# Keys and values of the memory computed inside the first feed-forward, on eight NeuronCores

## The chip, the cores and the metric

One Trainium2 chip, eight NeuronCores, one program on all of them. Each core owns 64 of the 512 tokens. Nothing is exchanged between the cores: the first feed-forward and the keys and values of the self attention are computed for all 512 tokens on every core, the rest for the core's own 64. The metric is the device time of one execution, in microseconds (us), on the slowest core.

## What is computed

```
h = x + 0.5 * SwiGLU_1(RMSNorm(x))                   # 1024 -> 2 x 2816 -> 1024, 512 tokens
p = RMSNorm(h) @ W_in  -> q | k | v | fourier | gate_f | gate_a
y = (sigmoid(gate_f) * (Fourier(f) @ W_fb) + sigmoid(gate_a) * (GQA(q, k, v) @ W_ab)) @ W_out
h = h + y
k_mem = RMSNorm(mem) @ W_ck ; v_mem = RMSNorm(mem) @ W_cv     # mem: 256 x 1024, 4 heads of 64
h = h + softmax(RMSNorm(h) @ W_cq @ k_mem^T / 8) @ v_mem @ W_co
h = h + 0.5 * SwiGLU_2(RMSNorm(h)) ; out = RMSNorm_final(h)
```

`k_mem` and `v_mem` depend on the memory alone, so they can be computed at any time before the cross attention. All inputs are f32.

## The kernel before

**Weights.** All weights come as one stream of 105 chunks of up to 128 x 2048 f32 (1024 KB), loaded in order by SyncE's queue (L390 to L412). `places` (L131) gives each chunk a buffer: six in a ring, and further ones that become free late in the program and hold something else before ("landing places", with their conditions in `SLOT_FREE`, L332). A load waits until the chunk that held its buffer before is used (`chunk_used`, a counter that TensorE raises after the last product of a chunk), or until its landing place is free. The queue issues strictly in order: a load that waits holds up all behind it.

**Split products.** In the first feed-forward, in k, v and the Fourier projection, and for the memory, a product is made of three matmuls (`product`, L352): high x high, high x low, low x high. ScalarE copies a chunk's high part into one of four places `w_hi` (`hi_through`, L516), VectorE writes the rest over the raw chunk (`lo_through`, L865). The place of a high part is the chunk's number among the split chunks modulo 4; from the chunk `k` on the count starts again at 0, modulo 2 (L151). A copy waits until the chunk that held its place before is used. TensorE waits for the low part (`lo_ready`). Everywhere else the chunk is streamed as the moving operand against 64 stationary columns, in plain f32 ("units", L324 to L360).

**Order.** There is no planner: each engine has its list of instructions, written out by hand, and runs it in order. In the first feed-forward (L937 on VectorE, L566 on ScalarE, L1289 on TensorE) there are 11 pairs of chunks, gate and up, six in the first half and five in the second, each half followed by four pairs of down chunks. For pair `j`, TensorE multiplies gate into `ps_a` and up into `ps_b`; VectorE does, in this order,

```
gate_t <- ps_a * row_factor     # after gate's products
lo_through(c + 2)               # low part of the next gate chunk
up_t <- ps_b * row_factor       # after up's products
up_t <- up_t * silu_t
lo_through(c + 3)               # low part of the next up chunk
ff_lo <- up_t - ff_hi
```

and ScalarE the high parts, silu and `ff_hi` beside it.

**The memory.** It is loaded twice by ScalarE's queue: `mem_early` (L593) after the first feed-forward, of which GpSimd makes the sums of squares (L452 to L456), and `mem` (L747) late in the self attention, which GpSimd scales by gain and row factor and splits into `mem_hi` and `mem_lo` (L487 to L499). The squares stand on GpSimd's list ahead of the rotary embedding of k and q (L459 to L472), whose results release the scores. The keys are two half chunks, `ck0` ahead of W_out and `ck1` behind it (`memory_keys`, L1523), the values one chunk `cv` (`memory_values`, L1536); their products stand between the steps of the cross attention: `ck0` ahead of the second half of the attention branch's combine, `ck1` and a part of `cv` around the projection `cq`, the rest of `cv` while scores and softmax run.

**The end.** From the cross attention on every chunk is used once, 64 tokens wide: W_cq, W_co, 22 chunks of the second feed-forward and 13 of its down projection.

Of the kernel before, what the change touches and what calls it, by code (L numbers as in the profile page):

```python
# [49 lines left out]
HALF_SPLIT = (6, 5)  # L50
DOWN_PAIRS = D_TILES // 2
# [49 lines left out]
_chunks("ck0", (D_TILES, P))  # L101

# [4 lines left out]
_chunks("ck1", (D_TILES, P))  # L107
_unit("cq", [(0, 0, 4, 0, COLS, 0), (0, 4, 4, 0, COLS, 4)], [(D_TILES, COLS)], D_TILES)
_chunks("cv", (D_TILES, COLS))
# [21 lines left out]
def places(count, extra):  # L131
# [3 lines left out]
    for c in range(N_CHUNKS):  # L135
# [10 lines left out]
SLOT, BEFORE = places(RING, {FIRST["gf0"]: 3, FIRST["yf0"]: 1, FIRST["ck0"]: 2, FIRST["out"] + 3: 2,  # L146
                             FIRST["cq"]: 1, FIRST["ffn2_0"] + 13: 4})
# [9 lines left out]
def encoder_block(nc, xT, memT, stream, gains, head_gains, rope, channel_dft, position_dft, identity,  # L157
                  pair_identity, outT):
    with ExitStack() as ctx:
# [5 lines left out]
        def sem(name):  # L165
# [14 lines left out]
                 "own_newton", "cross_neg_max", "cross_sum", "cross_inv", "head_gain"]  # L180
        small = {n: at(n, [P, 8], SM + 2 + i / 32) for i, n in enumerate(names)}
        token_factor, own_factor, neg_max, row_sum, row_inv = (small[n] for n in names[:5])
        own_neg_half, own_rsq, own_newton, cross_neg_max, cross_sum, cross_inv, head_gain = \
# [9 lines left out]
        newton = at("newton", [P, TOKENS], T + 2)  # L193
        neg_half = at("neg_half", [P, TOKENS], T + 4)
        rsq = at("rsq", [P, TOKENS], T + 6)
        pool_sum = at("pool_sum", [P, TOKENS], T)
        squares = [at(f"squares{b}", [P, TOKENS], T + 8 + 2 * b) for b in range(2)]

        gate_t = at("gate_t", [P, 2, TOKENS], T)
        silu_t = at("silu_t", [P, 2, TOKENS], T + 4)  # L200
        up_t = at("up_t", [P, 2, TOKENS], T + 8)
# [5 lines left out]
        ff_lo = at("ff_lo", [P, 12, TOKENS], F + 24, F32R)  # L207
        pool_square = at("pool_square", [P, TOKENS], F + 18)
        ch_raw = at("ch_raw", [P, 2 * P], F + 20)
        dft_raw = at("dft_raw", [P, TOKEN_TILES, 2 * OWN], F + 22)  # L210
# [3 lines left out]
        head_b = at("head_b", [P, 3, TOKENS], T)  # L214
        head_c = at("head_c", [P, 3, TOKENS], T + 6)
# [13 lines left out]
        o_own = at("o_own", [P, D_TILES, OWN], T + 8)  # L229
# [11 lines left out]
        mem = at("mem", [P, D_TILES, MEM_LEN], X)  # L241
        mem_lo = at("mem_lo", [P, D_TILES, MEM_LEN], X, F32R)
        mem_hi = at("mem_hi", [P, D_TILES, MEM_LEN], X + 8, F32R)
# [4 lines left out]
        mem_early = at("mem_early", [P, D_TILES, MEM_LEN], F + 32)  # L248
        mem_sq = at("mem_sq", [P, D_TILES, MEM_LEN], F + 40)
        mem_neg_half = at("mem_neg_half", [P, MEM_LEN], F + 41)  # L250
        mem_newton = at("mem_newton", [P, MEM_LEN], F + 42)
        mem_rsq = at("mem_rsq", [P, MEM_LEN], 98.5)

        memory_k = at("memory_k", [P, 2, MEM_LEN], 4)
        memory_v = at("memory_v", [P, 2, N_CROSS, HEAD_DIM], F + 16)
# [6 lines left out]
        silu_own = [at(f"silu_own{b}", [P, 2, OWN], T + 11 + .5 * b) for b in range(2)]  # L262
# [5 lines left out]
        raw_kib = [*(16 + 8 * b for b in range(RING)), F + 24, hi_kib[2], hi_kib[3], F + 8, X + 16, 8, F + 32, F + 40, F,  # L268
                   X, X + 8, hi_kib[0], hi_kib[1]]
# [7 lines left out]
        mem_stat_bank = ps_d[:, 1, 0:MEM_LEN]  # L277
# [8 lines left out]
        def turned_bank(u):  # L286
# [9 lines left out]
            "gains_loaded", "consts_loaded", "tables_loaded", "rope_loaded", "mem_loaded", "stored",  # L296
# [23 lines left out]
            "mem_early_loaded", "mem_squared", "mem_sum", "mem_gained", "mem_stat", "mem_neg_half", "mem_root",  # L320
            "mem_newton", "mem_factor", "mem_normed", "mem_hi", "mem_lo",
# [97 lines left out]
        def _(pool):  # L419
# [21 lines left out]

            pool.wait_ge(S["h_new"], 2 * D_TILES)
# [6 lines left out]


            pool.wait_ge(S["mem_early_loaded"], 16)
            tt(mem_sq[:, :, :], mem_early[:, :, :], mem_early[:, :, :], ALU.mult).then_inc(S["mem_squared"], 1)  # L452
            for n, half in enumerate((4, 2, 1)):
                pool.wait_ge(S["mem_squared"], n + 1)
                tt(mem_sq[:, 0:half, :], mem_sq[:, 0:half, :], mem_sq[:, half:2 * half, :], ALU.add)\
                    .then_inc(S["mem_squared" if half > 1 else "mem_sum"], 1)  # L456
# [18 lines left out]


            pool.wait_ge(S["q_zero"], 1)
            pool.wait_ge(S["mem_root"], 1)
            tt(mem_newton[:, :], mem_rsq[:, :], mem_rsq[:, :], ALU.mult).then_inc(S["mem_newton"], 1)
# [33 lines left out]
        def _(act):  # L513
# [52 lines left out]
            for half in range(2):  # L566
                for j in HALF_PAIRS[half]:
# [1150 lines left out]
```

## Time and profile before

| | |
|---|---|
| median of 3 runs (lowest, highest) | 615.14 us (614.46, 616.87) |
| the profiled execution: its time, span of its slowest core (2) | 616.61 us, 614.8 us |
| spans of the eight cores | 607.0 to 614.8 us |
| busy: TensorE, its weight loads, VectorE, ScalarE, GpSimd | 95%, 74%, 42%, 29%, 10% |
| moved by DMA | 106.63 MB, mean 173 GB/s |

In the page of the profile the span is cut into 40 slices of 15.4 us; a digit is the busy share of a slice in tenths, and `PEclk` the clock that was granted to TensorE, in tenths of 2.4 GHz:

```profile
PE   3899999999999999999999999996999998899996
PEclk9999999999999999999999999997999998899999
DMA  8951323122333321312113336983819999999993
```

The first feed-forward ends near slice 24, the self attention reaches to slice 31, the cross attention to slice 34. TensorE is busy nearly throughout; what "busy" hides (a stage's limit, a short wait) is read from narrower views.

### The profile page before, as it was taken

How to read it: one execution, taken by the hardware profiler on the slowest of the kernel's cores; microseconds unless marked ns; L12 is line 12 of the kernel's file. 1: busy time of each engine (PE TensorE's matmuls, PEld its weight loads, DVE VectorE, ACT ScalarE, POOL GpSimd, SP SyncE). 2: the span in 40 equal slices, each digit the busy share in tenths (PEclk: the TensorE clock that was granted, in tenths of full speed). 3: DMA queues.
4: the chain of work that ended last, by engine and by line, in shares of the span. 5: the costliest groups of instructions: out<-in, count | busy, mean ns of one | idle time of the engine just before them, and what ended most of it. 6: DMA issues, size and time to landing. Idle time of an engine off the chain costs nothing.

```text
span 614.8 us, 7172 instructions; the slowest of 8 cores (607.0 to 614.8 us)
## 1 busy us (share of the span) xinstructions
PE 584.5 (95%) x3082; PEld 452.9 (74%) x3082; DVE 255.8 (42%) x283; ACT 181.1 (29%) x224; POOL 60.4 (10%) x47
## 2 busy tenths in 40 slices
PE   3899999999999999999999999996999998899996
PEld 2688888888888888888888888575895467766632
DVE  4863535254333224425336534588643223212201
ACT  3642313223112112313115323535534332300010
POOL 4100000000000000000000001098003800000000
PEclk9999999999999999999999999997999998899999
DMA  8951323122333321312113336983819999999993
GB/s 205 322 190 69 136 70 102 52 65 90 102 138 111 113 118 69 138 43 85 44 58 113 138 136 196 323 306 101 286 57 261 291 277 345 340 337 313 330 337 129
DMA packets 17888, 106.63 MB, mean 173 GB/s; under 512 B 2368, under 2 KB 2880, under 8 KB 7360
## 3 DMA queue, kind: packets, MB, share of 16 engines
q1 hardware_dynamic: 16992, 103.39, 51.9%
q10 hardware_dynamic: 864, 2.78, 1.5%
q8 instruction: 24, 0.39, 0.3%
q14 instruction: 8, 0.07, 0.0%
HBM read 105.90 MB, written 0.26 MB: 173 GB/s over the span
## 4 chain that ended last, share of the span: by engine, by line
PE 86%; DMA 6%; DVE 4%; ACT 1%; SPq 1%; issue 1%; DVEq 0%; ACTq 0%
PE ps_b L1337 13%; PE ps_a L354 9%; PE ps_a L356 9%; PE ps_a L355 9%; PE ps_b L354 7%; PE ps_b L356 7%; PE ps_b L355 6%; DMA raw<-stream 6%; PE ps_d L356 4%; PE ps_d L354 4%; PE ps_d L355 4%; PE ps_d L1357 3%; PE ps_c L356 3%; PE ps_c L354 3%; PE ps_c L355 3%; DVE w_lo L860 1%
## 5 line engine op out<-in xcount | busy, mean ns | idle before, releaser
L860 DVE TENSOR_TENSOR w_lo<-raw,w_hi 128x2048 fp32r<-128x2048 f32 (+4 forms) x48 | 92.2, 1930 | 12.7 <-ACT w_hi L529 12.7
L529 ACT ACTIVATE w_hi<-raw 128x2048 fp32r<-128x2048 f32 (+4 forms) x48 | 75.7, 1585 | 52.6 <-PE ps_d L356 24.5
L354 PE MATMUL ps_a<-x_hi,w_hi 128*128 128x512 f32 x192 | 76.3, 397 | 11.3 <-DVE x_lo L877 11.3
L355 PE MATMUL ps_a<-x_lo,w_hi 128*128 128x512 f32 x192 | 75.7, 394 | 0.0
L356 PE MATMUL ps_a<-x_hi,w_lo 128*128 128x512 f32 x192 | 75.5, 393 | 0.0
L354 PE MATMUL ps_b<-x_hi,w_hi 128*128 128x512 f32 x176 | 69.0, 392 | 0.5 <-DVE w_lo L860 0.5
L355 PE MATMUL ps_b<-x_lo,w_hi 128*128 128x512 f32 x176 | 68.5, 389 | 0.0
L356 PE MATMUL ps_b<-x_hi,w_lo 128*128 128x512 f32 x176 | 68.5, 389 | 0.0
L1337 PE MATMUL ps_b<-raw,scaled 128*64 128x256 f32 (+1 forms) x400 | 51.9, 409 | 0.0
L354 PEld LDWEIGHTS ps_a<-x_hi,w_hi 128*128 128x128 f32 x192 | 36.6, 191 | 19.5 <-issue 11.9
L860 DVE TENSOR_TENSOR up_t<-ps_b,row_factor 128x1024 f32<-128x1024 f32 x11 | 13.5, 1225 | 76.5 <-PE ps_b L356 76.5
L355 PEld LDWEIGHTS ps_a<-x_lo,w_hi 128*128 128x128 f32 x192 | 36.6, 191 | 7.9 <-issue 0.2
L356 PEld LDWEIGHTS ps_a<-x_hi,w_lo 128*128 128x128 f32 x192 | 36.6, 191 | 7.7
L1337 PEld LDWEIGHTS ps_b<-raw,scaled 128*64 128x64 f32 x400 | 30.6, 140 | 14.4 <-issue 4.0
L529 ACT ACTIVATE ff_hi<-up_t 128x1024 fp32r<-128x1024 f32 x11 | 11.7, 1063 | 94.0 <-DVE up_t L860 94.0
L354 PEld LDWEIGHTS ps_b<-x_hi,w_hi 128*128 128x128 f32 x176 | 33.0, 188 | 7.9 <-DVE w_lo L860 0.9
L355 PEld LDWEIGHTS ps_b<-x_lo,w_hi 128*128 128x128 f32 x176 | 33.0, 188 | 7.1 <-issue 0.2
L356 PEld LDWEIGHTS ps_b<-x_hi,w_lo 128*128 128x128 f32 x176 | 33.0, 188 | 6.9
L443 POOL COPY h_own<-h 128x512 f32<-128x512 f32 x1 | 1.1, 1064 | 357.0 <-DVE h L971 357.0
L571 ACT ACTIVATE silu_t<-gate_t 128x1024 f32<-128x1024 f32 x11 | 11.7, 1061 | 81.8 <-DVE gate_t L860 81.8
L860 DVE TENSOR_TENSOR gate_t<-ps_a,row_factor 128x1024 f32<-128x1024 f32 x11 | 13.5, 1225 | 52.0 <-PE ps_a L356 51.9
L1357 PEld LDWEIGHTS ps_d<-pair_ident,unit_sb 128*128 128x128 f32 x220 | 27.0, 193 | 10.9 <-issue 8.7
(212 smaller groups left out, 960.7 us busy)
## 6 DMA issues: line engine op xcount, KB each, us to landing
raw<-stream SPq DMA_DIRECT2D x80, 1024.0 KB, 16.9
raw<-stream SPq DMA_DIRECT2D x8, 768.0 KB, 4.9
raw<-stream SPq DMA_DIRECT2D x8, 640.0 KB, 4.2
raw<-stream SPq DMA_DIRECT2D x8, 512.0 KB, 24.5
h<-xT SPq DMA_DIRECT2D x4, 512.0 KB, 10.8
raw<-stream SPq DMA_DIRECT2D x4, 256.0 KB, 9.2
mem_early<-memT ACTq DMA_DIRECT2D x1, 1024.0 KB, 19.9
mem<-memT ACTq DMA_DIRECT2D x1, 1024.0 KB, 10.6
```

The source lines that it names most:

```text
L354: nc.tensor.matmul(out, a[0], b[0], start=start, stop=False)
L355: nc.tensor.matmul(out, a[0], b[1], start=False, stop=False)
L356: return nc.tensor.matmul(out, a[1], b[0], start=False, stop=stop)
L443: nc.gpsimd.tensor_copy(h_own[:, :, :], h[:, :, 0:OWN]).then_inc(S["h_own_kept"], 1)
L529: return nc.scalar.activation(out, in_, ACT.Copy, scale=scale)
L571: nc.scalar.activation(silu_t[:, :, :], gate_t[:, :, :], ACT.Silu).then_inc(S["silu"], 1)
L860: return nc.vector.tensor_tensor(out, a, b, op)
L1337: last = nc.tensor.matmul(unit_bank(u)[(LOW, HIGH)[k % 2], col0:col0 + width], stack[:, k, :], raw[SLOT[c]][:, s], start=k < 2, stop=k >= ...
L1357: last = nc.tensor.matmul(turned_bank(u)[:, i * OWN:(i + 1) * OWN], unit_sb[u % 2][:, i * P:(i + 1) * P], pair_ident[:, :], start=True, st ...
```

## The change

- ck, cv and the memory itself become three split chunks of the stream, behind pair 2 of the first feed-forward (`MEM_AFTER = 2`). The memory is loaded once, as the stream's 9th chunk; its high part is copied with the gain g_mem (eight copies 256 wide), its low part made by eight operations 256 wide.
- GpSimd squares and sums the memory from that chunk. TensorE runs `memory()` after pair 2: the sum over the partitions, the products of keys into `ps_c[:, 0]` and of values into `ps_c[:, 1]`, and two transposes of the row factor. The row factor isn't applied ahead of the products any more but to their result: VectorE multiplies the keys by it and, after the transposes, the values by a column of it. ScalarE loads the table of the reciprocal root and then silu's again within pair 2.
- The loads `mem_early` and `mem`, GpSimd's scaling and splitting of the memory, `memory_keys`, `memory_values` and ScalarE's copies of their results go.
- The buffers freed by this (16 KB of `mem`, others) become landing places: three in X, free once `f1` is used, and two of the places of high parts. W_out and W_cq (five chunks) land in them, W_co and the first two chunks of the second feed-forward in others that were there before.
- silu is written over `gate_t`; `memory_k` and `memory_v` get `silu_t`'s room. Some small buffers move.
- On TensorE the four pieces of W_out and the combine of the attention branch are ordered anew, since no keys stand between them.

```
 for _h in range(2):
     for _j in HALF_PAIRS[_h]:
         _chunks(f"gate_up1_{_j}", (D_TILES, COLS), (D_TILES, COLS))
+        if _j == MEM_AFTER:
+            _chunks("ck", (D_TILES, COLS))
+            _chunks("cv", (D_TILES, COLS))
+            _chunks("mem", (D_TILES, COLS))
...
-SLOT, BEFORE = places(RING, {FIRST["gf0"]: 3, FIRST["yf0"]: 1, FIRST["ck0"]: 2, FIRST["out"] + 3: 2,
-                             FIRST["cq"]: 1, FIRST["ffn2_0"] + 13: 4})
+SLOT, BEFORE = places(RING, {FIRST["gf0"]: 3, FIRST["yf0"]: 1, FIRST["out"]: 5, FIRST["co0"]: 1,
+                             FIRST["co1"]: 2, FIRST["ffn2_0"] + 1: 1})
...
+        X_FREE = ("chunk_used", FIRST["f1"] + 1)
         SLOT_FREE = dict(zip(range(RING, len(raw)), (
             ("chunk_used", FIRST["k"]), ("chunk_used", HI_LAST[2] + 1), ("chunk_used", HI_LAST[3] + 1),
-            ("q_lo", 2), ("chunk_used", FIRST["f1"] + 1), ("scores", N_HEADS // 2), ("z_full", 1), ("z_full", 1),
-            ("pv", N_KV), ("chunk_used", FIRST["cv"] + 1), ("chunk_used", FIRST["cv"] + 1),
-            ("chunk_used", HI_LAST[0] + 1), ("chunk_used", HI_LAST[1] + 1))))
+            ("q_lo", 2), X_FREE, X_FREE, X_FREE, ("chunk_used", HI_LAST[0] + 1), ("chunk_used", HI_LAST[1] + 1),
+            ("scores", N_HEADS // 2), ("z_full", 1), ("z_full", 1), ("pv", N_KV))))
...
 # ScalarE, pair j
                     hi_through(c + 3)
...
+                    if j == MEM_AFTER:
+                        hi_through(FIRST["mem"])
                     act.wait_ge(S["product"], j + 1)
...
                     copy(ff_hi[:, two, :], up_t[:, :, :]).then_inc(S["ff_hi"], 1)
+                    if j == MEM_AFTER:
+                        act.preload_act_table(ACT.Abs_reciprocal_sqrt)
+                        act.wait_ge(S["mem_neg_half"], 1)
+                        nc.scalar.activation(mem_rsq[:, :], mem_neg_half[:, :], ACT.Abs_reciprocal_sqrt, scale=-2.0)\
+                            .then_inc(S["mem_root"], 1)
+                        act.preload_act_table(ACT.Silu)
+                        hi_through(FIRST["mem"] + 2)
...
 # VectorE, pair j
-                    tt(up_t[:, :, :], up_t[:, :, :], silu_t[:, :, :], ALU.mult).then_inc(S["product"], 1)
+                    tt(up_t[:, :, :], up_t[:, :, :], gate_t[:, :, :], ALU.mult).then_inc(S["product"], 1)
                     lo_through(c + 3)
...
+                    if j == MEM_AFTER:
+                        lo_through(FIRST["mem"])
                     dve.wait_ge(S["ff_hi"], j + 1)
...
                     minus(ff_lo[:, two, :], up_t[:, :, :], ff_hi[:, two, :]).then_inc(S["ff_lo"], 1)
+                    if j == MEM_AFTER:
+                        dve.wait_ge(S["mem_stat"], 1)
+                        half_mean(mem_neg_half[:, :], mem_stat_bank, D_MODEL).then_inc(S["mem_neg_half"], 1)
+                        dve.wait_ge(S["mem_neg_half"], 1)
+                        refine(mem_rsq[:, :], mem_rsq[:, :], mem_neg_half[:, :], mem_newton[:, :], S["mem_root"],
+                               S["mem_newton"], S["mem_factor"], 0)
+                        dve.wait_ge(S["mem_factor"], 1)
+                        lo_through(FIRST["mem"] + 1)
+                        dve.wait_ge(S["chunk_used"], FIRST["ck"] + 1)
+                        tt(memory_k[:, :, :], ps_c[:, 0, :].rearrange("p (m t) -> p m t", t=MEM_LEN),
+                           wide(mem_rsq[:, :]), ALU.mult).then_inc(S["memory_k"], 1)
+                        lo_through(FIRST["mem"] + 2)
...
 # TensorE
+            def memory():
+
+                pe.wait_ge(S["mem_sum"], 1)
+                nc.tensor.matmul(mem_stat_bank, ones[:, :], mem_sq[:, 0, :], start=True, stop=True)\
+                    .then_inc(S["mem_stat"], 1)
+                ck, cv, c = FIRST["ck"], FIRST["cv"], FIRST["mem"]
+                pe.wait_ge(*lo_ready(c))
+                for m in range(2):
+                    for k in range(D_TILES):
+                        last = product(ps_c[:, 0, m * MEM_LEN:(m + 1) * MEM_LEN], weight(ck, k, m), columns(c, k),
+                                       k == 0, k == D_TILES - 1)
+                last.then_inc(S["chunk_used"], 1)
...
                         project(ps_b, c + 1)
+                    if j == MEM_AFTER:
+                        memory()
+                if half == 0:
+                    pe.wait_ge(S["memory_k"], 1)
+                    pe.wait_ge(S["memory_v"], 2)
...
-            memory_keys(0, range(D_TILES))
+            piece(U["out0"], 0, [("merged", 1, 0)])
             combine(U["ya1"])
-            for i in range(2):
-                piece(U["out0"], i, [("merged", 1, 0), ("merged", 2, 4)])
-                piece(U["out1"], i)
+            piece(U["out1"], 0)
+            piece(U["out0"], 1, [("merged", 2, 4)])
+            piece(U["out1"], 1)
```

## Rows read from the trace of the kernel before

**Rows 1.** Chain of waits: shares by engine; its last load (start us, us, what).
```profile
PE 86%; DMA 6%; DVE 4%; ACT 1%; SPq 1%; issue 1%; DVEq 0%; ACTq 0%
...
579.62 25.70 DMA raw<-stream
```

**Rows 2.** Stretches: us, busy us of PE, PEld, DVE, ACT, POOL; clock; DMA; GB/s.
```profile
40.00:390.00 350.00, 350.00 (x1544) 287.42 (x1542) 144.86 (x118) 91.80 (x78) 2.44 (x2) 1.00 0.31 104
417.50:424.20 6.70, 3.28 (x15) 3.31 (x16) 6.64 (x5) 4.18 (x8) 6.56 (x4) 0.50 0.29 87
513.00:516.30 3.30, 2.96 (x14) 2.96 (x15) 0.28 (x1) 0.00 (x0) 0.00 (x0) 0.50 1.02 335
530.10:533.40 3.30, 3.30 (x18) 2.82 (x15) 0.00 (x0) 0.00 (x0) 0.00 (x0) 0.50 1.00 353
450.20:459.50 9.30, 9.30 (x77) 9.08 (x76) 4.65 (x10) 3.79 (x10) 0.00 (x0) 1.00 0.00 0
459.60:605.30 145.70, 138.66 (x962) 87.93 (x960) 32.29 (x71) 33.98 (x65) 18.50 (x15) 0.98 0.97 311
```

**Rows 3.** Timeline of TensorE at its two gaps: start us, us, what, idle before.
```profile
420.92 0.55 PE L354 MATMUL ps_a<-w_hi,x_hi 128*128 128x256 f32 x1 [6.18 <-DVE w_lo L860]
...
513.34 0.58 PE L354 MATMUL ps_a<-w_hi,mem_hi 128*128 128x256 f32 x1 [2.69 <-DVE w_lo L860]
```

**Rows 4.** Waits for weights in the units: us in total, times, longest us.
```profile
PEld ps_b L1337 <- DMA raw<-stream: 4.2, 5, 1.4
...
PE ps_b L1337 <- DMA raw<-stream: 2.0, 2, 1.5
```

**Rows 5.** Timeline of TensorE: the fourth and the last matmul of the first keys.
```profile
492.01 0.28 PE L354 MATMUL ps_a<-mem_hi,w_hi 128*128 128x256 f32 x1
...
494.40 0.28 PE L356 MATMUL ps_a<-mem_hi,w_lo 128*128 128x256 f32 x1
```

**Rows 6.** Timeline of VectorE at the end of pair 2.
```profile
81.07 1.23 DVE L860 TENSOR_TENSOR up_t<-ps_b,row_factor 128x1024 f32<-128x1024 f32 x1 [7.46 <-PE ps_b L356]
82.40 1.23 DVE L860 TENSOR_TENSOR up_t<-up_t,silu_t 128x1024 f32<-128x1024 f32 x1
83.54 2.29 DVE L860 TENSOR_TENSOR w_lo<-raw,w_hi 128x2048 fp32r<-128x2048 f32 x1
85.75 1.22 DVE L860 TENSOR_TENSOR ff_lo<-up_t,ff_hi 128x1024 fp32r<-128x1024 f32 x1
```

**Rows 7.** Timeline of VectorE: two operations 256 wide from PSUM.
```profile
460.43 0.88 DVE L1015 SCALAR_TENSOR_TENSOR f_lo<-ps_a,token_factor,f_hi 128x256 fp32r<-128x256 f32 x2 [2.26 <-ACT f_hi L529]
```

**Rows 8.** Timelines of ScalarE and VectorE around the chunk k.
```profile
368.09 1.92 ACT L529 ACTIVATE w_hi<-raw 128x2048 fp32r<-128x2048 f32 x1 [4.89 <-PE ps_d L356]
...
374.83 0.69 DVE L971 SCALAR_TENSOR_TENSOR h<-ps_d,h 128x512 f32<-128x512 f32 x1 [1.90 <-PE ps_d L356]
```

**Rows 9.** Timelines from 400 to 430 us: GpSimd, VectorE, TensorE.
```profile
402.57 6.30 POOL L421 TENSOR_TENSOR mem_sq<-mem_sq 128x1024 f32<-128x1024 f32 x3
408.82 2.39 POOL L421 TENSOR_TENSOR head_b<-head_a,rope_cos 128x1024 f32<-128x1024 f32 x1
...
403.61 3.29 DVE L995 SCALAR_TENSOR_TENSOR head_a<-kq,head_gain,head_b 128x1024 f32<-128x1024 f32 x1
...
426.79 2.16 DVE L860 TENSOR_TENSOR q_lo<-kq,q_hi 64x512 fp32r<-64x512 f32 x2 [0.67 <-ACT q_hi L529]
...
429.21 0.47 PE L1453 MATMUL ps_c<-k_both,q_hi 128*128 128x512 f32 x1
```

**Rows 10.** Timelines in the cross attention: scores, scaling, transposes.
```profile
518.10 1.03 PE L1581 MATMUL ps_c<-memory_k,memory_q 128*128 128x256 f32 x4
...
521.14 0.62 DVE L1202 TENSOR_SCALAR c_probs<-c_probs,cross_inv 128x256 f32<-128x256 f32 x2
...
521.84 0.60 PE L1588 MATMUL ps_a<-ident,c_probs 128*128 128x128 f32 x4
```

**Rows 11.** Timeline of SyncE's queue: the load that ends the still stretch.
```profile
459.55 0.33 SPq L397 DMA_DIRECT2D raw<-stream  x1
```

More of the change, by code:

```diff
@@ L439, in _ @@
                     tt(pool_sum[:, :], pool_sum[:, :], pool_square[:, :], ALU.add).then_inc(S["pool_summed"], 1)
+            c = FIRST["mem"]
+            mem = raw[SLOT[c]][:, :].rearrange("p (k t) -> p k t", t=MEM_LEN)
+            pool.wait_ge(raw_loaded[SLOT[c]], 16 * (USE[c] - (SLOT[c] == 0)))
+            pool.wait_ge(S["n_summed"], SUM_STEPS[1])
+            tt(mem_sq[:, :, :], mem, mem, ALU.mult).then_inc(S["mem_squared"], 1)
+            for n, half in enumerate((4, 2, 1)):
+                pool.wait_ge(S["mem_squared"], n + 1)
+                tt(mem_sq[:, 0:half, :], mem_sq[:, 0:half, :], mem_sq[:, half:2 * half, :], ALU.add)\
+                    .then_inc(S["mem_squared" if half > 1 else "mem_sum"], 1)
             pool.wait_ge(S["h_new"], 2 * D_TILES)
@@ L871, in lo_through @@
                     dve.wait_ge(S["hi_made"], NTH_SPLIT[n] + 1)
-                    minus(w_lo[SLOT[n]][:, 0:cols], raw[SLOT[n]][:, 0:cols], w_hi[HI_SLOT[n]][:, 0:cols])\
-                        .then_inc(S["lo_made"], 1)
+                    if n == FIRST["mem"]:
+                        dve.wait_ge(S["mem_squared"], 1)
+                        for k in range(D_TILES):
+                            s = slice(k * COLS, (k + 1) * COLS)
+                            last = nc.vector.scalar_tensor_tensor(
+                                w_lo[SLOT[n]][:, s], raw[SLOT[n]][:, s], gain[:, G_MEM, k:k + 1],
+                                bits(w_hi[HI_SLOT[n]][:, s]), ALU.mult, ALU.subtract)
+                        last.then_inc(S["lo_made"], 1)
+                    else:
+                        minus(w_lo[SLOT[n]][:, 0:cols], raw[SLOT[n]][:, 0:cols], w_hi[HI_SLOT[n]][:, 0:cols])\
+                            .then_inc(S["lo_made"], 1)
             def low(d, n, gain_row):
@@ L1286, in project_new @@
                         sum_rows(1)
+            def memory():
[4 more added lines that the diff above has]
+                pe.wait_ge(*lo_ready(c))
+                for m in range(2):
+                    for k in range(D_TILES):
+                        last = product(ps_c[:, 0, m * MEM_LEN:(m + 1) * MEM_LEN], weight(ck, k, m), columns(c, k),
+                                       k == 0, k == D_TILES - 1)
+                last.then_inc(S["chunk_used"], 1)
+                for m in range(2):
+                    for k in range(D_TILES):
+                        last = product(ps_c[:, 1, m * COLS:(m + 1) * COLS], weight(c, k, m), columns(cv, k),
+                                       k == 0, k == D_TILES - 1)
+                last.then_inc(S["chunk_used"], 2)
+                pe.wait_ge(S["mem_factor"], 1)
+                pe.wait_ge(S["consts_loaded"], 48)
+                for m in range(2):
+                    last = nc.tensor.transpose(mem_turn_bank[:, m * P:(m + 1) * P], mem_rsq[:, m * P:(m + 1) * P],
+                                               ident[:, :])
+                last.then_inc(S["mem_turned"], 1)
             pe.wait_ge(S["consts_set"], 4)
@@ L1412, in _ @@
             half_by_token("v", 1, S["v_full"])
-            pe.wait_ge(S["mem_sum"], 1)
-            nc.tensor.matmul(mem_stat_bank, ones[:, :], mem_sq[:, 0, :], start=True, stop=True).then_inc(S["mem_stat"], 1)
             def position_transform():
@@ L1631, in weight_stream, with gate_up @@
     q, k, v, f, gate_f, gate_a = (w_in[:, s:e] for s, e in zip(edges[:-1], edges[1:]))
-    def gate_up(gate, up, pairs):
+    (ck,), (cv,) = column_chunks(a["w_ck"][0]), column_chunks(a["w_cv"][0])
+    mem = feature_tiles(a["mem"][0]).reshape(P, -1)
+    def gate_up(gate, up, pairs, first):
         gate, up = column_chunks(gate), column_chunks(up)
-        return [c for j in pairs for c in (gate[j], up[j])]
+        return [c for j in pairs for c in (gate[j], up[j], *((ck, cv, mem) if first and j == MEM_AFTER else ()))]
     def blocks(w):
```

184 lines of the change are left out of this document (55 added, 129 removed).

## The prediction

> **What bounds the kernel now.** I read the views from coarse to fine. The chain of waits comes first: 86% of the span is TensorE's own work and 6% are waits for weights, at the start and at the end [rows 1]. The table of stretches says where this holds: from 40 to 390 us TensorE is busy all the time at the full clock while the DMA engines are a third used; from 450 to 459 us they move nothing; from 459.6 to 605.3 us they are 97% busy, at 311 GB/s [rows 2]. So there are three regimes: a first part in which TensorE's columns are the time, a middle with one gap of 6.18 us, and a last part in which TensorE (busy 138.66 of 145.7 us) and the loads run neck and neck. TensorE's timeline has a second gap of 2.69 us in the cross attention [rows 3], and at the end waits for weights of 2.0 us in its multiplies and 4.2 us in its weight loads [rows 4]; these overlap, so they lie between 2.0 and 6.2 us. The last load lands at 579.62 + 25.70 = 605.32 us, 26 us after its issue [rows 1]: a deep queue, not a late issue.
>
> **Part 1: the products move into the first feed-forward (+11.5 there).** Keys and values take 96 products before and after (2 halves x 8 tiles x 3 products, twice). From the fourth to the last product of `memory_keys(0)`, 20 products take 494.40 - 492.01 = 2.39 us, 0.12 us each [rows 5]. 96 x 0.12 = 11.5 us. In the first feed-forward nothing on TensorE is idle that they could fill, so they are added whole, and two transposes cost about 0.3 us.
>
> **Part 2: what `memory()` waits for (+8.0, +1.6).** TensorE calls `memory()` right after the "up" product of pair 2, at 81.07 us, and there it waits for the low part of `mem`. On VectorE this low part stands behind four things: the copy `up_t`, which can't start before that same "up" product ends; the product with silu; the low part of `cv` (`lo_through(c + 3)`, which was that of the next "up" chunk); and then eight operations 256 wide. The first three run from 81.07 to 85.75 us, where the next operation of VectorE begins today [rows 6]. For the eight I have two neighbours: two operations 256 wide from PSUM take 0.88 us [rows 7], 0.44 each, and one 1024 wide from SBUF takes 1.23 us [rows 6], 0.31 for a quarter; I take 0.41, since a short one carries its fixed part, 3.3 us in all (2.5 to 3.5). TensorE stands still for 85.75 + 3.3 - 81.07 = 8.0 us. ScalarE is no part of it: its copies of `cv` and `mem` need the chunks of pairs 1 and 2 used and end before 81 us. The memory's load, its squares and their three sums on GpSimd (the sums take 6.30 us [rows 9]) lie under pairs 1 and 2, four products of 48 matmuls, 48 x 0.227 = 10.9 us each, and the one matmul that sums them lies in the stall.
> What the stall does to the clock is read from the two gaps there are: in the gap of 6.18 us the granted clock was 0.50 (1.2 of 2.4 GHz) from 417.5 to 424.2, so 3.3 us beyond the restart at 420.92, and after the gap of 2.69 us it was 0.50 to 516.3, 3.0 us beyond the restart at 513.34 [rows 2, 3]. Half of some 3.2 us is lost: 1.6 us.
> By the Trainium skill ("TensorE: Matmul & The Clock Gate", "HAM oscillation — how this bites in real kernels") bursts of matmuls that are shorter than the waits between them drop to the low clock again and again; for the two long gaps this agrees with the rows, and for the cross attention left bare it is rival 3.
> Part 2 has a rear side: the next chunks' low parts come after it on VectorE. The low part of `gate_3` would be done some 8 us after `mem`'s (low part of ff 1.22, half mean, three refining steps, beside them two table loads and a high part on ScalarE, then a low part of 2.29 [rows 6]); the 11.5 us of products cover it. If that cover failed, the rest would be added to the stall.
>
> **Part 3: keys of the self attention get a busy place (+4.3, +1.5).** The high parts rotate over four places, and `k` starts again at place 0. Before, 38 chunks stood ahead, and place 0 was last held by the chunk one before the end of the feed-forward: ScalarE's copy for `k` waited for it, started at 368.09 and took 1.92 us, and the low part followed with 2.29 as in [rows 6], all under the last down chunk, which ends at 374.83 us [rows 8]. With three more split chunks 41 stand ahead, and 40 mod 4 is 0: place 0 is now held by the last down chunk itself. So the copy starts at 374.83, not at 368.09, and TensorE waits 1.92 + 2.29 and the steps between, 4.3 us. Behind this wait stand on ScalarE the last two `high` and squares, on VectorE the last two updates of `h` and their low parts and sums, some 4 us more; the six tiles of `k` that are ready take 6 x 6 products of 350 / 1544 = 0.227 us [rows 2], 8.2 us, and cover that. The gap is longer than that of 2.69 us, so the clock falls here too: 1.5 us.
>
> **Part 4: GpSimd and VectorE are relieved in the middle (-4.5).** Today GpSimd squares and adds the memory until 408.87 us and begins the rotation only at 408.82; beside it a VectorE operation 1024 wide with both inputs in SBUF takes 3.29 us [rows 9] where one without company takes 1.23 [rows 6]. Without this, `head_b` and `head_a` end at about 404.2 instead of 406.9, the rotation begins there (4.6 us earlier), the second chain follows at 407.0 when ScalarE has its squares, and the normed queries come some 4.4 us earlier. The low part of `f0`, which ends TensorE's gap at 420.92, moves to 416.1, and `q_lo`, which ends at 428.95 and releases the scores at 429.21 [rows 9], to 424.6. What is late next is `q_lo` itself: TensorE then has f0 and a combine done 1.7 us before it. Gain 4.5 us; bounds 2 (only GpSimd's late start counts) and 6.2 (the whole gap).
>
> **Part 5: cross attention and tail (-11).** On TensorE's side 11.5 us of products go, with the wait of 2.69 us for the low part of `cv` and the 1.6 us of low clock behind it: -15.8. What they covered becomes bare: about 0.8 us until the row factor of `cq`, 0.8 us until `memory_q`, and from the end of the scores (518.10 + 1.03) to the transposes at 521.84, 2.7 us, which VectorE's scaling (ended at 521.14 + 0.62 = 521.76) sets, not the products [rows 10]. That is +4.3, and I add 1.5 for one more fall of the clock: -10.0. With the weights in time at the end another 3.0 us go: -13.0.
> On the loads' side the new landing places don't open earlier: the queue of loads stands still before the chunk issued at 459.55 us [rows 11], which waits for `f1` to be used, as it will after the change, and the new places X open at that moment too. So the busy stretch starts at the same point of the work, and only its bytes shrink: ck, cv and the second load of the memory, 3 x 1.049 MB, at 0.311 MB per us [rows 2]: -10.1. The memory's load no longer stands among the first ones, which can give some 2 us more. TensorE (-13.0) then waits for the loads (-10.1 to -12): I take -11, bounds -8 and -16.
>
> **Sum.** 11.5 + 0.3 + 8.0 + 1.6 + 4.3 + 1.5 - 4.5 - 11 = +11.7 us. It is made in the profiled execution: 616.61 us with a span of 614.8. That one lies 1.5 us over the median of the runs, 615.14; the difference carried over gives 615.1 + 11.7 = 626.8, so 627.
>
> **Rivals.**
> 1. It gets faster: the low parts of `cv` and `mem` are ready before `memory()` begins, and `k` doesn't wait. For it: VectorE is idle for 7.46 us just before 81.07 [rows 6], more than the 2.29 + 3.3 us needed, and both high parts are made by then. It decides from the point where these two operations stand ahead of `up_t` on VectorE. Against it: in the diff they stand behind it. Time: +11.8 - 4.5 - 13.0 = -5.7, 609.4 us. Chance 0.04.
> 2. Only the stall in `memory()` is there, `k` finds its place free: 626.8 - 5.8 = 621 us. Against it stands the count of the chunks. Chance 0.07.
> 3. The bare cross attention stays at the low clock: TensorE's work from `cq` to the last combine there is some 9 us, about half of it would be paid again, and the tail then gains 6 to 7 instead of 11: 631 us. For it: after three short gaps the clock was 0.50 from 530.1 to 533.4 already [rows 2]. Chance 0.09.
> 4. The gains are all at their far bounds (6.2 and 16) and the clock stays up in the new gaps: 11.8 + 8.0 + 4.3 - 22.2 = +1.9, 617 us, no difference that can be told. Chance 0.04.
> 5. The new places do nothing at all for the loads and the tail keeps its waits: part 5 gives 8, 630 us. It lies in the forecast's own range, 621 to 632.
>
> **Numbers.** The forecast with rival 5 holds 0.76. Range 619 to 632: below it lie rivals 1 and 4, above it some of rival 3. 0.5% is 3.1 us, about what can be told from no change. Faster 0.04, within it 0.05 (rival 4 and the edge of rival 2), slower 0.91.
>
> **What would show it.** On TensorE a gap of 8 us ended by VectorE's `w_lo` just ahead of the first product into ps_c, near 89 us, and one of 4.3 us ahead of `k`, with the clock at 0.50 around both; pair 3 some 21 us late; in the middle a gap of 1 to 2 us instead of 6.18; in the cross attention no product of `mem`, but gaps before `cq`'s combine and the transposes; ffn2 some 11 us later than before, the end too. A first gap under 3 us, or `k` without one, proves the step wrong that it stands for; a busy stretch of loads that starts before `f1` is used would overturn part 5.

## The result and the profile after

The changed kernel takes 633.7 us (runs of 633.30 and 634.09), the kernel before 615.37 (median of 4, 614.46 to 616.87). The ratio is 1.0291, 95% interval 1.0263 to 1.0320: slower by 18 us, where 627 (619 to 632) was predicted. In some runs of these kernels the cores of one die or of both ran at a lower clock for a long stretch; these runs are left out of every time in this document.

The profiled execution took 634.09 us, with spans of 625.5 to 632.3 us. Core 2 is the slowest, as before. The chain of waits, by engine, answers to [rows 1]:

```profile
PE 90%; DVE 4%; DMA 2%; issue 1%; ACT 1%; SPq 1%; DVEq 0%; ACTq 0%
```

The 6% of waits for weights have become 2%. TensorE's own share rose from 86 to 90%, of a longer span. The question is which of its work got longer. TensorE's timeline, the instructions that stood idle before (start us, us, operation, idle before and what ended it), answers to [rows 3]:

```profile
90.80 0.58 PE L351 MATMUL ps_c<-w_hi,w_hi 128*128 128x256 f32 x1 [7.58 <-DVE w_lo L847]
...
403.73 0.47 PE L351 MATMUL ps_a<-x_hi,w_hi 128*128 128x512 f32 x1 [4.43 <-issue]
...
447.58 0.36 PE L351 MATMUL ps_a<-w_hi,x_hi 128*128 128x256 f32 x1 [2.50 <-DVE w_lo L831]
...
532.00 0.66 PE L1380 MATMUL ps_d<-pair_ident,unit_sb 128*128 128x64 f32 x4 [0.96 <-ACT unit_sb L510]
533.36 1.55 PE L1571 MATMUL ps_c<-memory_k,memory_q 128*128 128x256 f32 x4 [0.70 <-DVE memory_q L1186]
537.33 1.12 PE L1577 MATMUL ps_a<-ident,c_probs 128*128 128x128 f32 x4 [2.42 <-DVE c_probs L1196]
539.23 1.97 PE L1584 MATMUL ps_d<-c_pt,memory_v 128*64 128x64 f32 x16 [0.78 <-DVE c_pt L1199]
541.94 3.68 PE L1360 MATMUL ps_b<-raw,co_own 128*64 128x512 f32 x8 [0.74 <-ACT co_own L510]
```

These are, in order, the stall in `memory()` (8.0 was said), the wait for `k` (4.3), the rest of the middle's gap (6.18 before, 1 to 2 said), and the small waits of the bare cross attention, the last two of which had been there before the change. The gaps lie where they were expected and within half a us of the size. What is wrong stands in the second column: the scores take 1.55 us against 1.03 before, the transposes 1.12 against 0.60 [rows 10]. The table of stretches (us; busy us and count of PE, PEld, DVE, ACT, POOL; granted clock; DMA; GB/s) says why, and answers to [rows 2]:

```profile
86.90:96.90 10.00, 6.10 (x28) 6.11 (x29) 7.50 (x15) 4.47 (x4) 0.00 (x0) 0.50 0.01 3
404.30:407.50 3.20, 3.20 (x9) 2.53 (x8) 3.01 (x5) 3.18 (x5) 0.67 (x2) 0.50 0.98 317
534.00:554.30 20.30, 16.35 (x80) 11.73 (x80) 3.87 (x9) 4.87 (x11) 0.00 (x0) 0.50 1.01 338
554.40:620.00 65.60, 65.60 (x505) 40.79 (x504) 12.13 (x29) 6.84 (x16) 0.00 (x0) 1.00 0.92 310
486.10:617.70 131.60, 125.92 (x842) 77.58 (x842) 27.67 (x68) 28.92 (x59) 1.58 (x2) 0.92 0.96 320
```

Besides the middle, where it did so before as well, TensorE works at 0.50, 1.2 of 2.4 GHz, in three further places. The longest lies in the cross attention: 20.3 us, in which it is busy for 16.35 and loses half of them, 8.2 us. Before, the two low stretches there held 2.96 + 3.30 us of its work [rows 2], a loss of 3.1. On the other cores that stretch is 10.2 us (core 7) or 13.7 (the six others).

Where the time went can be read from the moments at which a chunk was used, each against the same moment before. The slowest core is core 2; the median core's column is the median of the eight cores' moments after the change, less that median before. A step alone runs from the moment in the row above; for the median it is taken from the eight cores' own steps, so these do not add up to that column exactly.

| later than before, us | slowest core | median core | step alone (slowest, median) | predicted |
|---|---|---|---|---|
| up of pair 2 | +1.75 | +0.8 | +1.75, +0.8 | 0 |
| gate of pair 3 | +24.5 | +23.0 | +22.75, +22.3 | +21.4 |
| k | +30.8 | +29.7 | +6.3, +6.3 | +5.8 |
| f1 | +26.5 | +26.1 | -4.3, -3.3 | -4.5 |
| end of the second feed-forward's chunks | +20.5 | +17.3 | -6.0, -7.6 | -10.0 |
| last chunk | +17.5 | +16.1 | -3.1, -1.8 | -1.0 (loads in TensorE's place) |

### The profile page after: what moved, and what is told of

The parts are those of the page before. It is cut to its first block, busy times and chain, and to the rows that moved or that the text cites. A ratio compares the mean times of both kernels' runs of the same rounds, so it can differ in the third digit from the quotient of the medians.

```text
span 632.3 us, 7176 instructions; the slowest of 8 cores (625.5 to 632.3 us)
## 1 busy us (share of the span) xinstructions
PE 593.2 (94%) x3084; PEld 459.4 (73%) x3084; DVE 257.1 (41%) x297; ACT 185.7 (29%) x230; POOL 38.2 (6%) x30
## 4 chain that ended last, share of the span: by engine, by line
PE 90%; DVE 4%; DMA 2%; issue 1%; ACT 1%; SPq 1%; DVEq 0%; ACTq 0%
PE ps_b L1360 16%; PE ps_a L351 8%; PE ps_a L353 8%; PE ps_a L352 8%; PE ps_b L351 6%; PE ps_b L353 6%; PE ps_b L352 6%; PE ps_d L1380 4%; PE ps_c L351 4%; PE ps_c L353 4%; PE ps_c L352 4%; PE ps_d L353 3%; PE ps_d L352 3%; PE ps_d L351 3%; DMA raw<-stream 2%
## 5 line engine op out<-in xcount | busy, mean ns | idle before, releaser
L831 DVE TENSOR_TENSOR w_lo<-raw,w_hi 128x2048 fp32r<-128x2048 f32 (+3 forms) x47 | 92.5, 1977 | 23.6 <-ACT w_hi L510 23.6
L510 ACT ACTIVATE w_hi<-raw 128x2048 fp32r<-128x2048 f32 (+3 forms) x47 | 75.5, 1615 | 67.8 <-PE ps_d L353 31.3
L351 PE MATMUL ps_a<-x_hi,w_hi 128*128 128x512 f32 x192 | 77.1, 401 | 16.8 <-DVE x_lo L857 12.4
L510 ACT ACTIVATE ff_hi<-up_t 128x1024 fp32r<-128x1024 f32 x11 | 11.7, 1063 | 90.8 <-DVE up_t L831 90.8
L552 ACT ACTIVATE gate_t<-gate_t 128x1024 f32<-128x1024 f32 x11 | 11.7, 1062 | 85.5 <-DVE gate_t L831 85.5
L353 PE MATMUL ps_c<-ff_hi,w_lo 128*128 128x512 f32 x88 | 34.2, 389 | 0.0
```

The lines of the kernel that those rows point to most:

```text
L351: nc.tensor.matmul(out, a[0], b[0], start=start, stop=False)
L353: return nc.tensor.matmul(out, a[1], b[0], start=False, stop=stop)
L510: return nc.scalar.activation(out, in_, ACT.Copy, scale=scale)
L552: nc.scalar.activation(gate_t[:, :, :], gate_t[:, :, :], ACT.Silu).then_inc(S["silu"], 1)
L831: return nc.vector.tensor_tensor(out, a, b, op)
```

## The experiments

The kernel before ran beside experiments 1 to 4 at 614.5 us (a single run), beside 5 to 8 at 614.2 and beside 9 at 614.3 us. The three sets ran on different chips.

**1. The low part of `mem` ahead of `up_t` (rival 1's order).**

```
 tt(gate_t ...); lo_through(c + 2)
+if j == MEM_AFTER: lo_through(FIRST["mem"])
 dve.wait_ge(...); tt(up_t ...)
 ...
 lo_through(c + 3)
-if j == MEM_AFTER: lo_through(FIRST["mem"])
```

> The changed kernel with one thing moved: VectorE makes the low parts of cv and mem ahead of up_t in pair 2, in its idle time, not behind up_t and the product. Theory (the wait for mem's low part costs its 7.6 us and the low clock after it some 3 us): the gap ahead of the first product into ps_c goes, pair 3 starts 10.7 us earlier than in the changed kernel, the time is 633.7 - 10.7 = 623 us. Rival (the wait only hides others, the low part of gate 3 or the memory's row factor takes its place): gain under 5 us, 629 us or more, and a gap ahead of gate 3.

Measured: 622.0 us (621.75 to 622.68). VectorE's timeline shows how the eight operations fit into what was idle time, and that `up_t` is not delayed: VectorE stands idle for another 0.27 us until TensorE has made its input:

```profile
79.79 3.25 DVE L847 SCALAR_TENSOR_TENSOR w_lo<-raw,gain,w_hi 128x256 fp32r<-128x256 f32 x8 [0.90 <-ACT w_hi L510]
83.32 1.23 DVE L831 TENSOR_TENSOR up_t<-ps_b,row_factor 128x1024 f32<-128x1024 f32 x1 [0.27 <-PE ps_b L353]
```

On the median core gate of pair 3 now comes 12.2 us after its old distance from pair 2, against 22.3 in the changed kernel: the stall was worth 10.1 us, 7.58 of idle time and 2.5 of clock. What is left, 12.2, are the 96 products and two transposes (11.8 predicted).

**2. Another place for k's high part.**

```
-HI_SLOT ... (n - NTH_SPLIT[FIRST["k"]]) % TAIL_HI
+HI_SLOT ... (n - NTH_SPLIT[FIRST["k"]] + 1) % TAIL_HI
```

> The changed kernel with the count of high parts from k on started at place 1, not 0, so that k's place was last held by an early down chunk. Theory (k's copy waits for the last down chunk): the gap of 4.4 us ahead of k goes, and the low clock behind it, 3.2 us at half, with it: 6.0 us, 633.7 - 6.0 = 627.7 us. Rival (the last two updates of h and their low parts end the wait anyway): a gap of 2 to 4 us stays, gain under 2.5 us, 631 us or more.

Measured: 623.6 us (623.57, 623.63). ScalarE copies k's high part at 386.48 us, some 12 us before TensorE ends the last down chunk, and the gap is gone. The count of the chunks was the cause. On the median core this step gives 6.3 us. The time fell by 10.1, since the slowest core's low clock in the cross attention also lasts 13.7 us here and not 20.5, which is 3.1 us on its way from f1 to the end of the second feed-forward's chunks.

**3. Both.**

> Both edits. Theory: they add up, 633.7 - 16.7 = 617 us, within 0.5% of the kernel before; what is left against it is the 11.5 us of products that the first feed-forward now carries, less the gains in the middle and at the end. Rival (the loads, which start no earlier in the work, take over at the end): the end gains less than the start of ffn2 does, 621 us or more, with waits for weights in the last units.

Measured: 616.6 us (614.95 to 617.25), the kernel before within a us or two. Nothing of the two stalls is left, and core 2 still works at the low clock after the cross attention begins:

```profile
517.20:537.60 20.40, 16.45 (x81) 11.81 (x81) 3.87 (x9) 4.87 (x11) 0.00 (x0) 0.50 1.00 342
```

**4. Both, and TensorE kept at work in the cross attention.**

```
+def filler(n):
+    for _ in range(n):
+        nc.tensor.matmul(ps_a[:, 1, 0:MEM_LEN], k_both[:, 0, 0, 0:P], k_both[:, 0, 0, 0:MEM_LEN], ...)
```

It is called with 6, 5, 19, 6 and 5 ahead of the combine of `cq`, the scores, the transposes, the products with the values and `co`; nothing reads the result.

> Both edits, and 41 short matmuls into an unread bank put into the five waits of the cross attention that the moved products used to fill (6 and 5 around cq's combine, 19 behind the scores, 6 and 5 behind the transposes and the values). They compute nothing that is used. Theory (the bare cross attention lost 4 us against the forecast because TensorE's clock fell to half for 14 to 20 us): the granted clock stays at 1.00 there, ffn2 starts 4 us earlier than with both edits alone, 613 us, faster than the kernel before. Rival (the clock falls because the useful matmuls there are narrow, and the filler only takes time): clock 0.50 as before and no gain or a loss of up to 2 us, 617 to 619 us.

Measured: 611.2 us (610.72 to 611.52), below the one run of the kernel before beside it (614.5). The stretch of the cross attention, and TensorE's timeline in it:

```profile
510.00:530.00 20.00, 19.09 (x166) 15.61 (x167) 6.76 (x20) 7.66 (x16) 0.00 (x0) 1.00 0.98 339
```

```profile
516.78 2.61 PE L1557 MATMUL ps_a<-k_both 128*128 128x256 f32 x19
519.55 0.70 PE L1586 MATMUL ps_a<-ident,c_probs 128*128 128x128 f32 x4 [0.17 <-DVE c_probs L1197]
...
521.04 1.15 PE L1594 MATMUL ps_d<-c_pt,memory_v 128*64 128x64 f32 x16
...
522.93 1.94 PE L1361 MATMUL ps_b<-raw,co_own 128*64 128x512 f32 x8
```

The products with the values take 1.15 us instead of 1.97, `co` 1.94 instead of 3.68: the same instructions at twice the clock. From the use of f1 to the end of the second feed-forward's chunks every core now takes 109.6 to 109.7 us. In the changed kernel core 2 takes 116.7, core 7 112.6 and the six others 113.6, and before the change it was 121.1 to 122.7. So the low clock costs this stage 7.0 us on core 2, 3.0 on core 7 and 3.9 on the others; without it the median core gains 11.5 us by the change in this stage, against 7.6.

**5. The filling alone, both stalls left in.**

> The changed kernel with one addition: 41 matmuls 256 columns wide, whose result nothing reads, in five places of the bare cross attention (6 before the combine of cq, 5 before the scores, 19 before the transposes, 6 before the products with the values, 5 before co). At 0.107 us each they take 4.4 us, where TensorE stands idle for some 5.6 us now. Theory (the low clock in the bare cross attention is what the prediction under-sized): the granted clock stays at 1.00 there, the half of some 10 us comes back and the gaps ahead stay, so 633.7 - 5 = 628.7 us, between 628 and 630. Rival (the stage is bound by the other engines, the low clock costs nothing): 633 to 638, since the matmuls can only delay the real ones. The gaps of 7.6 us before the products of the memory and of 4.4 us before k stay in both.

Measured: 628.83 us, from one run; the profile is of another execution. There core 4 works at 1.00 through the cross attention, from 525 to 545 us (busy 19.16 of 20.0 us), and takes 109.6 us from f1 to the end of the second feed-forward's chunks, as in experiment 4. By this one run the low clock there costs the changed kernel 4.9 us.

**6. Four landing places later.** The kernel of experiment 4 with

```
-{FIRST["gf0"]: 3, FIRST["yf0"]: 1, FIRST["out"]: 5, FIRST["co0"]: 1, FIRST["co1"]: 2, FIRST["ffn2_0"] + 1: 1}
+{FIRST["gf0"]: 3, FIRST["yf0"]: 1, FIRST["out"]: 5, FIRST["ffn2_0"] + 13: 4}
```

> Both orders mended and the unread matmuls in the cross attention (the kernel that ran at 611.2 us), but the last four landing places (8, F + 32, F + 40, F) join only at the fourteenth chunk of the second feed-forward, where the kernel before let its last four join, instead of at co0, co1 and ffn2. Theory (new landing places do nothing for the loads: their rate of 0.31 MB per us is the limit from the use of f1 on): 611.2 us within 1 us, last landing within 1 us of that kernel's. Rival (a deeper set of places lets the loads run ahead, as the prediction's sum and its rival 5 differ by 3 us): TensorE's waits for weights at the end grow from 0.7 to 2 us or more, 613 to 615.

Measured: 611.54 us (611.34 to 611.68); against the kernel before 0.9961, 95% interval 0.9945 to 0.9977. The last landing is 0.4 us later on the median core, waits for weights in the multiplies are 1.1 us instead of 0.7. Between these two sets of runs the four places that open early at the end of the program are worth some 0.4 us.

**7. A third of the products.** The kernel of experiment 4 with `nc.tensor.matmul(..., weight(ck, k, m)[0], columns(c, k)[0], ...)` in place of `product(...)`, and the same for the values.

> The kernel that ran at 611.2 us (both orders mended, unread matmuls in the cross attention), with one product instead of three for keys and values of the memory in the first feed-forward (high part by high part; the two products with the low parts are left out), so 32 matmuls instead of 96. Rival A (the products are added whole to TensorE's time): 64 x 0.12 = 7.7 us less, 603.5. Theory (they cover the low part of gate_3, which is done 94.2 us into that kernel's span while the last product ends at 94.7): TensorE stands some 7 us before gate_3 instead, the granted clock falls behind it, so 611.2 - 0.5 + 1.5 to 3 = 612 to 614.

Measured: 613.6 us (median of 9 runs, 612.88 to 615.62), 2.4 us slower with 64 matmuls less (2.1 against experiment 6, which ran beside it). TensorE's timeline:

```profile
91.73 0.44 PE L1303 MATMUL ps_d<-ident,mem_rsq 128*128 128x128 f32 x2 [2.97 <-DVE mem_rsq L881]
95.99 0.77 PE L352 MATMUL ps_a<-x_hi,w_hi 128*128 128x512 f32 x1 [3.82 <-DVE w_lo L832]
```

The products, some 7.7 us by the estimate above, were covering 2.97 us of waiting for the memory's row factor and 3.82 for the low part of `gate_3`; laid bare, they also bring the low clock, 6.8 us of it on that core. With this order on the other engines, leaving out two thirds of the products gains nothing.

**8. GpSimd relieved in the kernel before.**

```
-tt(mem_sq[:, :, :], mem_early[:, :, :], mem_early[:, :, :], ALU.mult)
-for n, half in enumerate((4, 2, 1)): ... mem_sq ... ALU.add
+tt(mem_sq[:, 0, :], mem_early[:, 0, :], mem_early[:, 0, :], ALU.mult)
```

> The kernel before, with GpSimd relieved before the rotation: it squares only the first of the eight tiles of the memory and adds none (so the memory's norm lacks the other seven tiles). This is part 4 of the prediction alone. Theory: the rotation begins some 5 to 6 us earlier, VectorE's head_b and head_a take 1.2 to 1.3 us instead of 2.0 and 3.3, TensorE's gap in the middle shrinks from 6.2 to 2 to 3 us, the scores and the use of f1 come 4 to 4.5 us earlier, and, since the loads of the tail begin when f1 is used, the end moves with them: 615 - 4 = 611. Rival (the middle's gain is given back at the end by waits for weights): 614 to 615.

Measured: 611.8 us (median of 6, 609.41 to 612.43), 0.996 of the kernel before (0.9942 to 0.9979): 2.4 us less, where 4 was expected. GpSimd, then TensorE, on core 4, the slowest:

```profile
403.79 2.41 POOL L421 TENSOR_TENSOR head_b<-head_a,rope_cos 128x1024 f32<-128x1024 f32 x1 [4.75 <-DVE head_a L991]
```

```profile
416.34 0.36 PE L354 MATMUL ps_a<-w_hi,x_hi 128*128 128x256 f32 x1 [2.06 <-DVE w_lo L856]
424.64 0.62 PE L1449 MATMUL ps_c<-k_both,q_hi 128*128 128x512 f32 x1 [1.47 <-DVE q_lo L856]
```

Counted from the use of `k`, the rotation starts 4.5 us earlier than on core 2 before [rows 9]. The gap in the middle is 2.05 us on every core. Before, it was 6.18 on four cores, among them core 2, from which the prediction was made, and only 3.14 to 4.26 on the four others. On three cores, one of them core 4, 1.47 us come back before the scores. From the use of `k` to that of f1 the median core takes 68.8 us instead of 72.0: 3.2 us less, and not 4 to 4.5. The time lies below the rival's 614 to 615: the gain is not given back at the end.

**9. All new idle places filled, no order changed.** Experiment 5 with 64 unread matmuls ahead of the wait in `memory()` and 37 ahead of `k`.

> The changed kernel with unread matmuls in all its new idle places, and neither order mended: the 41 in the cross attention (that kernel ran at 628.8 us), 64 more ahead of the wait for the memory's low part (64 x 0.107 = 6.8 us in a gap of 7.6) and 37 ahead of k (4.0 us in a gap of 4.4). The waits themselves stay; only the clock is kept. Theory (what the two stalls cost over their idle time is the low clock behind them: 10.1 - 7.6 = 2.5 us in memory() on the median core, and 6.1 to 6.7 - 4.4 = 1.7 to 2.3 at k): 628.8 - 2.5 - 2 = 624.3 us, between 623 and 625.5, with gate_3 and k that much earlier. Rival (the rest comes from a wait for other engines, not from the clock): 628 to 630.

Measured: 625.0 us (median of 5, 624.29 to 626.39), 1.0173 of the kernel before (1.0151 to 1.0194). The first stall and the stretch behind it:

```profile
81.83 8.01 PE L1290 MATMUL ps_c<-x_hi 128*128 128x256 f32 x64
```

```profile
81.83:95.00 13.17, 13.17 (x109) 13.02 (x108) 10.57 (x17) 5.96 (x5) 0.00 (x0) 1.00 0.24 82
399.00:410.00 11.00, 11.00 (x51) 8.76 (x50) 5.66 (x8) 3.66 (x5) 1.98 (x2) 1.00 0.98 275
```

The waits for the other engines are still there, covered by work that nobody reads, and the clock falls in neither place on any of the eight cores: 3.9 us less than experiment 5's one run, 8.7 less than the changed kernel. This separates the two prices: 8.7 us of the changed kernel's time are the low clock in the three places, and the two waits themselves, 7.58 and 4.43 us, come on top. Experiments 1 and 2 took each wait away together with the clock behind it, 10.1 and 6.3 us.

## Why the prediction was right or wrong

The direction was right. The time came out 6.7 us above the forecast and 1.7 above its range; in the profiled execution the span grew by 17.5 us where 11.7 was said. The step that failed is the price of the low clock: above all the 1.5 us "for one more fall of the clock" in part 5, where the low clock measured 3.0 to 7.0 us, and the 1.6 us in part 2, which measured 3.05. That TensorE would then wait for the loads failed too, to the kernel's advantage. By its steps:

**Part 1 (products, +11.8): right.** Experiment 1 leaves 12.2. That nothing on TensorE could take them up held, and the "rear side" of part 2 held more strictly than it was put: the products cover two waits, for `gate_3` and for the row factor, and experiment 7 shows both.

**Part 2 (stall 8.0, clock 1.6): the mechanism and the stall right, the clock mis-sized.** VectorE's timeline has the four steps in the order given:

```profile
82.82 1.22 DVE L831 TENSOR_TENSOR up_t<-ps_b,row_factor 128x1024 f32<-128x1024 f32 x1 [7.46 <-PE ps_b L353]
84.15 1.23 DVE L831 TENSOR_TENSOR up_t<-up_t,gate_t 128x1024 f32<-128x1024 f32 x1
85.29 2.29 DVE L831 TENSOR_TENSOR w_lo<-raw,w_hi 128x2048 fp32r<-128x2048 f32 x1
87.49 3.25 DVE L847 SCALAR_TENSOR_TENSOR w_lo<-raw,gain,w_hi 128x256 fp32r<-128x256 f32 x8
```

The eight short operations took 3.25 us where 3.3 was taken; the first three are those of [rows 6]. The stall is 7.58 and not 8.0, because the matmul of the row sums runs first. But behind it the clock stayed low until 96.9, 6.1 us beyond the restart at 90.80, where the two old gaps had 3.0 and 3.3; TensorE's 6.10 us of work there cost 3.05, not 1.6. On the other cores the low clock reached 3.7 to 5.7 us beyond the restart. The step that failed was to take the tail of two shorter gaps for that of a longer one; what sets the length of the tail no run here shows.

**Part 3 (k, 4.3 + 1.5): right.** ScalarE and VectorE:

```profile
399.39 1.91 ACT L510 ACTIVATE w_hi<-raw 128x2048 fp32r<-128x2048 f32 x1 [11.69 <-PE ps_d L353]
```

```profile
401.33 2.29 DVE L831 TENSOR_TENSOR w_lo<-raw,w_hi 128x2048 fp32r<-128x2048 f32 x1 [10.98 <-ACT w_hi L510]
```

The copy starts with the end of the last down chunk, as the count modulo 4 said; the gap is 4.43. With the clock it comes to 6.0 to 6.3 us on seven cores and 7.4 on core 7; 5.8 was said.

**Part 4 (-4.5): right on core 2 (-4.3), less elsewhere.** VectorE's `head_b` and `head_a`, then the later pair beside GpSimd and `q_lo`:

```profile
432.35 1.22 DVE L995 SCALAR_TENSOR_TENSOR head_b<-head_c,head_b 128x1024 f32<-128x1024 f32 x1
433.60 1.28 DVE L999 SCALAR_TENSOR_TENSOR head_a<-kq,head_gain,head_b 128x1024 f32<-128x1024 f32 x1
...
437.76 2.59 DVE L831 TENSOR_TENSOR head_c<-head_c,head_a 128x512 f32<-128x512 f32 x1 [0.72 <-ACT head_c L607]
...
453.44 1.41 DVE L831 TENSOR_TENSOR q_lo<-kq,q_hi 64x512 fp32r<-64x512 f32 x2 [0.66 <-ACT q_hi L510]
```

`head_a` takes 1.28 us instead of 3.29 [rows 9]. The gap went from 6.18 to 2.50 on core 2. The prediction took core 2 for all: the four cores with a gap of 6.18 gain 4.3 to 5.3 us, the four with a shorter one 1.2 to 2.3. The part has two sources, which the prediction did not keep apart. GpSimd's early squares give 3.2 us on the median core by experiment 8. `q_lo` takes 1.41 us instead of 2.16 [rows 9] once GpSimd's work on the memory behind the rotation is gone too; no run shows this alone. From `k` to f1 experiment 8 takes 68.8 us on five cores and 70.3 on the three that wait 1.47 us for `q_lo`; the changed kernel takes 68.1 to 68.7.

**Part 5 on TensorE's side (-10.0 up to the second feed-forward): wrong, and the largest miss.** The waits that were said to become bare did so: 0.96 us before `cq`'s combine (0.8 said), 0.70 before the scores (0.8) and 2.42 before the transposes (2.7). The 0.78 and 0.74 behind them had been there before, with TensorE at full clock:

```profile
523.22 1.15 PE L1596 MATMUL ps_d<-c_pt,memory_v 128*64 128x64 f32 x16 [0.78 <-DVE c_pt L1205]
525.11 1.94 PE L1337 MATMUL ps_b<-raw,co_own 128*64 128x512 f32 x8 [0.74 <-ACT co_own L529]
```

The 1.5 us for one more fall of the clock were too little. The low clock cost this stage 7.0 us on core 2, 3.9 on six cores and 3.0 on core 7 (experiment 4), and the part gave 6.0 (7.6 on the median core). The other terms add up: with the clock kept, the median core gains 11.5 us here, which is the forecast's 10.0 without its 1.5 for the clock. Rival 3 had this mechanism, and its 6 to 7 us is near what core 2 gained up to the end of the second feed-forward's chunks; the whole part gave 9.1, as the waits for weights went too. It was given 0.09, though its ground, three short gaps with the clock at 0.50 behind them [rows 2], was the only row of the trace that showed such a stage, and the change was about to make that stage barer. Experiments 4, 5 and 9 show the cause: with TensorE kept at work through the same waits the clock stays up and the time comes back.

The rule of the Trainium skill weighed ahead ("TensorE: Matmul & The Clock Gate", "HAM oscillation — how this bites in real kernels") is about bursts shorter than the waits between them. In the kernel before, TensorE had worked on without such waits ahead of the gaps of 6.18 and 2.69 us, so there the rows agree only in that the clock fell. In the rows above only the transposes are such a burst (1.12 us behind 2.42); the scores, the products with the values and `co` are longer than the waits before them, at either level of the clock, and they ran at 0.50 all the same.

**Part 5 on the loads' side (-10 to -12, "TensorE then waits for the loads"): wrong.** The start was right: f1 is used 26.49 us later, the queue's next load is issued 26.49 us later, and between 459.0 and 486.0 us DMA is as busy (0.53) as before in the same stretch of the work. But the loads then took 131.6 us instead of 145.7 [rows 2], 14.1 less, at 320 GB/s instead of 311; the last landed at 617.70, 12.4 us later than before [rows 1], while TensorE was 20.5 us later at that point. The last chunk was used 6.2 us after it had landed (1.15 before), and the waits of [rows 4] are gone. So TensorE bound the end, and the 3.0 us of waits for weights, which were to be traded for slower loads, were truly gained (3.1 on the slowest core). Once the clock is kept (experiment 4) the waits for weights come back, 0.7 us: the two run neck and neck only there. Rival 5 was right about the four places that open last (experiment 6; the five for W_out and W_cq were not tried by themselves) and wrong about the waits.

**What no step had.** Pair 2 ended 1.75 us late on core 2 and 0.8 on the median core. The eight cores' differences go from -1.6 to +4.0, and the kernels built on the change have medians of +0.2 to +1.1. It may be the scatter of the first loads or the lack of an early transfer; this stays open.

The sum, on the slowest core: start 1.75, part 1 and 2 1.35 more than said, part 3 0.5, part 4 0.2, part 5 with the tail 1.9 (9.1 instead of 11): 5.7 of the 5.8 us by which the span grew beyond the prediction (17.5 against 11.7). The clock was under-charged by some 5.7 us on this core: 1.45 in `memory()`, 0.35 at `k` and 3.9 in the cross attention (7.0, less the 1.5 charged and the 1.65 of the fall after 530.1 us [rows 2] that was there before). The loads, which were to hold the tail back by 2, did not.

## What to carry to other kernels

Work that covers waits in one stage costs twice when it is moved: its full length where TensorE is already busy, and the clock of the stage that it leaves. Price the stage left bare at half clock, for all that TensorE does there and not for one fall, as soon as a single row of it shows the low clock.

A transplant needs the orders of all engines with it. Two lines, a place in VectorE's list and an index of a rotation, were worth 17 us here, more than the change itself could win; count which buffer and which queue entry stand ahead of the first instruction that the moved work waits for.

To tell a wait from the clock that follows it, fill the wait with unread matmuls: if the time falls, the clock was the rest of the price. With both orders and the filling, the same change comes out 0.4% below the kernel before (0.9961, interval 0.9945 to 0.9977, in the form of experiment 6): a small gain.

## What the runs showed of the hardware

How long the clock stays low differs from core to core: in one execution of the changed kernel the cross attention, with the same instructions and gaps, ran at 0.50 for 10.2 us on one core, 13.7 on six and 20.5 on one, which alone makes some 3 us of span. A kernel that is timed on its slowest core pays the worst of eight.

41 unread matmuls 256 columns wide, spread over waits of 0.7 to 2.4 us, held the clock at 1.00 through the cross attention on all eight cores of experiment 4; in the profiles of experiments 5, 6, 7 and 9 it fell on one core of the eight behind `co`. 64 held it through a wait of 7.6 us and 37 through one of 4.4, on all eight cores of experiment 9.

VectorE and GpSimd take turns. Under part 4 above, `head_c` 512 wide takes 2.59 us and ends at 440.35, where the same operation 1024 wide, at 428.59 us with GpSimd idle, takes 1.22:

```profile
428.59 1.22 DVE L831 TENSOR_TENSOR head_c<-head_c,head_a 128x1024 f32<-128x1024 f32 x1
```

On GpSimd at the time of the slow one

```profile
437.39 2.41 POOL L418 TENSOR_TENSOR head_c<-head_c,rope_sin 128x1024 f32<-128x1024 f32 x1
```

ended at 439.80, 0.55 us earlier: the operation on VectorE ran behind it, not beside it. The Trainium skill has this ("SBUF — State Buffer", "SBUF: two separate sides"): a VectorE operation with two inputs in SBUF and a GpSimd operation that reads SBUF exclude each other for the whole instruction. The trace agrees, and `head_a` in part 4, 1.28 us instead of 3.29 beside GpSimd's sums, fits it too.
